# Dilated denominators inverted by two engines, in pieces of one bank

## What was changed

The denominators of banks 0 and 1 (the left half) are inverted by VectorE with its reciprocal, a bank at a time, and multiplied there. Those of banks 2 and 3 (the right half) stay with ScalarE, as ln and exp of 512 columns each, placed after other exps of the next head (after groups 6, 10, 14 and 18 instead of 2, 4, 6 and 8). GpSimd multiplies the right half. The semaphore of the output is split in two, and whoever waited for the whole waits for the half it needs.

```diff
--- before.py
+++ after.py
@@ -159,7 +159,7 @@
 
 LOOK = 4
 
-RDEN_AT = (2, 4, 6, 8)
+RDEN_AT = (6, 10, 14, 18)
 
 NEXP = 3
 
@@ -434,9 +434,9 @@
     s_vst, s_vsa = [sem("v_row_stored%d" % i) for i in range(4)], [sem("v_rows_a_stored%d" % i) for i in range(4)]
     s_vb, s_va, s_kc = [sem("v_b_loaded%d" % i) for i in range(4)], [sem("v_near_loaded%d" % i) for i in range(2)], [sem("k_mid_reordered"), sem("k_near_reordered")]
     s_vm = [[sem("v_mid%d_loaded%d" % (c, i)) for c in range(4)] for i in range(2)]
-    s_pv, s_att, s_atta = sem("pv_done"), sem("att_b_written"), sem("att_a_written")
+    s_pv, s_att, s_attn, s_attf = sem("pv_done"), sem("att_b_written"), sem("att_a_left_written"), sem("att_a_right_written")
     s_tr = [sem("h_transposed%d" % i) for i in range(2)]
-    s_ln, s_rdena = sem("log_den_a"), sem("rden_a_ready")
+    s_ln, s_rdena, s_recip = sem("log_den_a"), sem("rden_a_right_ready"), sem("rden_a_left_ready")
     s_drow, s_rrow, s_rst, s_rden = sem("den_row_gathered"), sem("den_row_inverted"), sem("rden_row_stored"), [sem("rden_spread%d" % e) for e in range(2)]
     s_wab, s_gw, s_wo = sem("w_ab_loaded"), [sem("w_gate_loaded%d" % c) for c in range(8)], sem("w_out_loaded")
     s_sig, s_mul, s_mg = sem("sigmoid_ready"), sem("gated"), sem("merged_ready")
@@ -481,7 +481,7 @@
 
     def att_written(s, mixer, h):
 
-        return (s_atta, s * 4 + h // 2 + 1) if mixer else (s_att, s * 8 + h + 1)
+        return (s_attf, s * 4 + h // 2 + 1) if mixer else (s_att, s * 8 + h + 1)
 
     def table_loaded(s, h):
 
@@ -698,7 +698,9 @@
                 if what in ("a", "b"):
                     x = int(what == "b")
                     if tcn == c == 0:
-                        pe.wait_ge(*att_written(s, 1 - x, 7))
+                        pe.wait_ge(*((s_att, s * 8 + 8) if x else (s_attn, s * 4 + 4)))
+                    if tcn == 2 and c == x == 0:
+                        pe.wait_ge(s_attf, s * 4 + 4)
                     for k in range(4):
                         i = pe.matmul(bank(b), lhsT=wab[:, x * 4096 + k * D + c * 128:x * 4096 + k * D + c * 128 + 128],
                                       rhs=att[1 - x][:, k * S + tcn * 512:k * S + tcn * 512 + 512], start=(k == 0), stop=(k == 3))
@@ -868,15 +870,15 @@
 
     def act_rden(act, s, hp, k):
 
-        half = den[:, k % 2 * 1024:k % 2 * 1024 + 1024]
+        b = 2 + k % 2
+        part = den[:, b * 512:b * 512 + 512]
         if k < 2:
             for e in range(2):
-                for b in (2 * k, 2 * k + 1):
-                    act.wait_ge(*freed(("acc", s, 1, 2 * hp + e, b)))
-            act.activation(out=half, in_=half, func=AF.Ln).then_inc(s_ln, 1)
+                act.wait_ge(*freed(("acc", s, 1, 2 * hp + e, b)))
+            act.activation(out=part, in_=part, func=AF.Ln).then_inc(s_ln, 1)
         else:
             act.wait_ge(s_ln, 2 * (s * 4 + hp) + k - 1)
-            act.activation(out=half, in_=half, func=AF.Exp, scale=-1.0).then_inc(s_rdena, 1)
+            act.activation(out=part, in_=part, func=AF.Exp, scale=-1.0).then_inc(s_rdena, 1)
 
     def act_mixer(act, s, mixer):
         if mixer == 1 and s == 0:
@@ -1146,16 +1148,24 @@
         dve.wait_ge(s_pv, group_index(s, 1, h * NG[1] + DONE[1][b]))
         if b == 0:
             if hp:
-                dve.wait_ge(*att_written(s, 1, 2 * hp - 2))
+                dve.wait_ge(s_attn, s * 4 + hp)
             else:
                 dve.wait_ge(*att_written(s, 0, 7))
+        if b == 2 and hp:
+            dve.wait_ge(s_attf, s * 4 + hp)
         for t, p0 in ((den, 64 - 64 * e), (num[hp % 2], 64 * e)):
             i = dve.tensor_copy(out=t[64 * e:64 * e + 64, b * 512:(b + 1) * 512], in_=bank(b, 0, 512, p0, 64))
         i.then_inc(s_free[b], 1)
 
     def dve_att_a(dve, s, hp):
-        dve.wait_ge(s_rdena, 2 * (s * 4 + hp + 1))
-        dve.tensor_tensor(out=att[1][:, hp * S:(hp + 1) * S], in0=num[hp % 2][:], in1=den[:], op=ALU.mult).then_inc(s_atta, 1)
+
+        for b in range(2):
+            part = den[:, b * 512:b * 512 + 512]
+            for e in range(2):
+                dve.wait_ge(*freed(("acc", s, 1, 2 * hp + e, b)))
+            dve.reciprocal(out=part, in_=part).then_inc(s_recip, 1)
+        dve.wait_ge(s_recip, 2 * (s * 4 + hp + 1))
+        dve.tensor_tensor(out=att[1][:, hp * S:hp * S + 1024], in0=num[hp % 2][:, 0:1024], in1=den[:, 0:1024], op=ALU.mult).then_inc(s_attn, 1)
 
     def dve_mixer(dve, s, mixer):
         if mixer == 0:
@@ -1410,12 +1420,18 @@
                 pool_late(pool, 11)
             if hp < 3:
                 pool_k_mid(pool, s, hp + 1)
+            pool_att_a(pool, s, hp - 1)
             if hp == 2:
 
                 pool.dma_start(out=wab[:], in_=wab_d.ap()).then_inc(s_wab, 16)
         pool.wait_ge(s_pv, group_index(s, 1, 6 * NG[1]))
         for c in range(5):
             pool.dma_start(out=gw[c][:], in_=wgate_d.ap()[c]).then_inc(s_gw[c], 16)
+
+    def pool_att_a(pool, s, hp):
+
+        pool.wait_ge(s_rdena, 2 * (s * 4 + hp + 1))
+        pool.tensor_tensor(out=att[1][:, hp * S + 1024:hp * S + 2048], in0=num[hp % 2][:, 1024:2048], in1=den[:, 1024:2048], op=ALU.mult).then_inc(s_attf, 1)
 
     def pool_k_mid(pool, s, hp):
         if hp >= 2:
@@ -1499,6 +1515,7 @@
             for c in (5, 6, 7):
                 pool.dma_start(out=gw[c][:], in_=wgate_d.ap()[c]).then_inc(s_gw[c], 16)
             pool.dma_start(out=wout[:], in_=wout_d.ap()).then_inc(s_wo, 16)
+            pool_att_a(pool, s, 3)
             pool_merge(pool, s)
             pool.wait_ge(*full(("b", s, 3, 7)))
             for j in range(3):
@@ -1665,7 +1682,8 @@
 
     def sp_merge(sp, s):
 
-        sp.wait_ge(*att_written(s, 1, 7))
+        sp.wait_ge(s_attn, s * 4 + 4)
+        sp.wait_ge(s_attf, s * 4 + 4)
         for i in range(2):
             sp.wait_ge(s_parst[i], 48 * 6)
         for t, part in ((g1t, 2), (b2t, 3), (a2t, 4)):
```

## The program it belongs to

```python
DILATED_PATTERNS = ((128, 1), (512, 4), (2048, 16))
...
    for window, dil in DILATED_PATTERNS:
        half = window // (2 * dil)
...
        o, lse = _banded_window_attention(to_res(q), to_res(k), to_res(v), half)
...
    w = jax.nn.softmax(jnp.stack(lses), axis=0)
    out = jnp.einsum("pbsh,pbshd->bshd", w, jnp.stack(outs).astype(jnp.float32))
...
    merged = jax.nn.sigmoid(ga) * ya + jax.nn.sigmoid(gb) * yb
    return jnp.einsum("bsd,de->bse", merged, w_out)
```

## The kernel as it stood

| what | value |
|---|---|
| times of three runs | 3299.79, 3680.74, 3656.03 us (median 3656.03) |
| the profiled execution: its time; its span | 3298.46 us; 3296.9 us (cores 3281.0 to 3296.9) |
| granted TensorE clock, all cores | 0.989 to 0.990 |
| busy: PE, DVE, ACT, POOL | 3101.4 (94%), 1806.6 (55%), 1447.9 (44%), 713.9 (22%) us |
| ACT ln and exp of denominators, 128x1024 | 24 and 24, mean 1055 and 1061 ns |
| ACT sigmoid, 128x512 | 192, mean 597 ns |
| DVE multiply by inverted denominators, 128x2048 | 12, mean 2293 ns |
| DVE copy out of PSUM, 64x512 | 2 x 96, mean 689 ns |
| POOL multiply in the FFN, 128x1024 | 132, mean 2353 ns |

### Its profile

The page is one execution under the profiler, slowest core; times in us unless marked ns, Lnnn a source line. Parts: engine busy times, 40 slices in busy tenths (PEclk is TensorE's granted clock), DMA queues, the critical chain, the costliest instruction groups (busy, mean ns, idle before and its releaser), DMA issues.

```text
span 3296.9 us, 52756 instructions; the slowest of 8 cores (3281.0 to 3296.9 us)
## 1 busy us (share of the span) xinstructions
PE 3101.4 (94%) x18692; PEld 1605.0 (49%) x18692; DVE 1806.6 (55%) x2431; ACT 1447.9 (44%) x1946; POOL 713.9 (22%) x454
## 2 busy tenths in 40 slices
PE   2878899989999999999998999999998999899999
PEld 1444584444444445467444444444547644444444
DVE  3422345667776643245567777564233457777732
ACT  3443473344444325467334444332636533444421
POOL 0223220013332011322002333101223101233300
PEclk9989999999999999999999999999999999999999
DMA  7884655442424783346444241576524634342142
GB/s 171 174 163 108 137 106 133 92 116 38 90 39 90 210 216 98 84 111 120 118 93 100 45 84 33 136 215 176 119 75 109 153 71 106 68 77 52 26 128 103
DMA packets 234638, 361.14 MB, mean 110 GB/s; under 512 B 163968, under 2 KB 176784, under 8 KB 227344
## 3 DMA queue, kind: packets, MB, share of 16 engines
q1 hardware_dynamic: 213072, 240.59, 26.7%
q0 software_dynamic: 20736, 116.04, 20.2%
q10 hardware_dynamic: 576, 1.12, 0.1%
HBM read 373.71 MB, written 76.75 MB: 137 GB/s over the span
## 4 chain that ended last, share of the span: by engine, by line
PE 72%; DMA 13%; DVE 5%; ACT 4%; issue 3%; POOL 1%; SPq 0%; DVEq 0%; ACTq 0%; POOLq 0%
PE ps L740 26%; PE ps L584 10%; PE ps L710 10%; PE ps L703 5%; DMA x_next<-x 5%; PE ps L688 4%; PE ps L776 4%; PE ps L611 3%; PE ps L641 3%; PE ps L613 3%; PE ps L572 3%; DMA stat<-sums 1%; DVE ps L1069 1%; DMA w_ada<-w_ada 1%; ACT squares L822 1%
## 5 line engine op out<-in xcount | busy, mean ns | idle before, releaser
L740 PE MATMUL ps<-hT,w_up 128*128 128x512 bf16 x4224 | 918.1, 380 | 12.3 <-DVE t_val L1260 8.1
L740 PEld LDWEIGHTS ps<-hT,w_up 128*128 128x128 bf16 x4224 | 413.2, 98 | 511.7 <-issue 19.0
L867 ACT ACTIVATE exp<-ps 128x1024 bf16<-128x1024 f32 (+7 forms) x432 | 381.7, 890 | 184.3 <-PE ps L613 163.5
L1260 DVE SCALAR_TENSOR_TENSOR t_val<-ps,spt,t_val 128x384 f32<-128x384 f32 (+3 forms) x528 | 359.9, 744 | 175.1 <-ACT t_val L967 168.2
L1313 POOL TENSOR_TENSOR gT<-t_gate,t_val 128x1024 bf16<-128x1024 f32 x132 | 308.5, 2353 | 435.1 <-DVE t_gate L1260 402.0
L776 PE MATMUL ps<-w_down,gT 128*128 128x512 bf16 x1824 | 394.3, 379 | 5.6 <-DMA w_down<-w_down 4.6
L1260 DVE SCALAR_TENSOR_TENSOR t_gate<-ps,spt,t_gate 128x384 f32<-128x384 f32 (+3 forms) x528 | 359.7, 744 | 26.6 <-ACT t_gate L967 19.7
L710 PE MATMUL ps<-hT,w_gate 128*128 128x512 bf16 x1536 | 346.2, 379 | 0.0
L584 PE MATMUL ps<-hT,w_qk 128*128 128x512 bf16 x1536 | 332.5, 379 | 1.8 <-DMA w_qk<-w_qkv 1.8
L776 PEld LDWEIGHTS ps<-w_down,gT 128*128 128x128 bf16 x1824 | 178.2, 98 | 221.7 <-issue 7.4
L967 ACT ACTIVATE t_gate<-ps,spt 128x1024 f32<-128x1024 f32 x132 | 158.8, 1207 | 216.9 <-POOL gT L1313 175.4
(11 more groups left out here) (186 smaller groups left out, 3610.0 us busy)
## 6 DMA issues: line engine op xcount, KB each, us to landing
w_up<-w_up POOLq DMA_DIRECT2D x66, 512.0 KB, 5.9
x_merge<-x SPq DMA_DIRECT2D x48, 512.0 KB, 5.3
x<-x_merge SPq DMA_DIRECT2D x48, 512.0 KB, 2.7
x<-x SPq DMA_DIRECT2D x48, 512.0 KB, 3.7
y<-x SPq DMA_DIRECT2D x48, 512.0 KB, 4.4
x_next<-x SPq DMA_DIRECT2D x32, 512.0 KB, 5.1
rden<-rden_rows SPq DMA_DIRECT2D x24, 512.0 KB, 6.8
w_gate<-w_gate POOLq DMA_DIRECT2D x24, 512.0 KB, 9.9
```

Source lines behind the costliest of these rows:

```text
L740: i = pe.matmul(bank(4 * half + tcn), lhsT=wup[u % 3][:, half * 1024 + k * 128:half * 1024 + k * 128 + 128], rhs=hT[:, k * S + tcn * 512:k ...
L867: act.activation(out=tap(expb[p % NEXP], 1024, 0, [(512, 2), (1, cols)]), in_=bankap(b, 0, [(512, 2), (1, cols)]), func=AF.Exp, scale=0.12 ...
L1260: return dve.scalar_tensor_tensor(out=t[:, lo:hi], in0=bank(b, src, hi - lo), scalar=w, in1=t[:, lo:hi], op0=ALU.mult, op1=ALU.add)
```

## Forecast, written ahead of the run

TensorE, busy 94% of the span, was taken to set the dilated mixer's pace, ScalarE close behind. From 3,298.5 us, minus 9 us of exp waits, plus 3 us at the sequence ends: 3,292 us, range 3,278 to 3,308.

## Timing with the edit

The edit hardly moved the run time (-0.27%).

The changed kernel takes 0.9973 of the time of before (95% interval 0.9961 to 0.9985), median 3288.11 us. The profiled execution took 3290.44 us; its slowest core spans 3288.9 us (before 3296.9), and the mean of the eight cores, worked out from their spans, fell from 3288.1 to 3275.6. Some executions of either kernel ran at a lower granted clock and lie up to 17% above the others, so that plain medians, of before above all (3656.03 and later 3367.1 us), say little; all ratios leave those executions out.

The account below looks back on a forecast made before the run.

Parts of the forecast that it names:

- Only this can be won: Dilated mixer: old inversions cost TensorE only part of its exp waits, 16.4 us in 38 places; 9 us would vanish.
- VectorE's work fits between two pairs: Dilated mixer: reciprocals 6.8 us plus half multiply 1.15, 8.0 in all, fit barely in 8.8 us between two pairs' copies.
- 3 us lost at the three ends: After each sequence's last pair: no wait for the left half, but VectorE's gating starts 2.5 us later; 1 us per sequence.
- GpSimd as idle and free: Dilated mixer: GpSimd multiplies 1,024 columns in 2.35 us and is idle at that point.

## Review

### Why the prediction was right or wrong

The time came out close to the forecast: 3288.11 us measured, 3,292 predicted, and 0.9973 of before against a forecast of 0.998. This was in good part luck. The sum had two terms, and both were too unfavourable: 9 us of gain where 16.5 were won, and 3 us of loss where 0.6 were lost. What brought the total back were losses of 5.1 us that the sum did not have, and a slowest core that gained less than the mean one.

**Main cause, as measured.** The kernel gained because ScalarE no longer holds TensorE up in the heads in which it inverts denominators. Before, four 1.06 us activations stood between the exps of heads 2, 4 and 6, and such a head took 14.45 us in the second and third sequences, against 12.5 for a head without them; now, in the second and third sequences, five of six such heads take 12.5 to 12.6. Nine such heads gave 16.5 us in the mean of the eight cores. Shorter pieces and their spreading both count in such a head. With half-size pieces in the old, bunched places such a head took 13.13 us: the shorter pieces give 1.3 us a head and the spreading 0.6; that kernel took 0.9978 of before (0.9966 to 0.9990), an interval that overlaps the 0.9973 of the changed one (0.9961 to 0.9985). With full-size pieces spread out and no work for VectorE or GpSimd, the time was 1.0003 of before: heads 2, 4 and 6 fell to 13.3-13.6 us, but the multiply then waited for the last piece, VectorE copied the banks late, and the heads behind them rose from 12.5 to 13.6.

**Step that failed: "Only this can be won".** The prediction took TensorE's waits for exp, 16.4 us over the run, as all that the old inversions could cost, and estimated that 9 of them would vanish. The row fell by 9.8 us, to 6.6, so the estimate of the row was good; but the heads gained 16.5, as much as the whole row held. The row of waits was too small a measure. In one slow head it listed 1.3 us, while the head was 1.9 us longer than its neighbour; TensorE's busy time in it was 13.09 us against 12.50 for the same work, so part of the waiting stood in the busy column. The length of a head with and without the pieces, 14.45 against 12.5 us in the trace of before, would have given 9 x 1.95 = 17.6 us. With the half-size pieces in the old places the row was as blind: it was 6.5 us, as low as that of the changed kernel, while heads 2, 4 and 6 were still 0.6 us longer.

**Step that held in the second and third sequences: VectorE's work fits between two pairs.** A reciprocal of 512 columns was put at 3.4 us from the 158 ns of one column and the 253 of sixteen; it took 3.32, and both with the multiply 7.9 instead of 8.0. The slope over fifteen columns carried over to 512. The Trainium skill, VectorE: DVE Perf Modes, section First, the fixed hardware budget, says that the reciprocal is an iterative divide with a repeat count of 8, not one pass; the trace agrees in kind, 6.5 ns a column against 1.2 for the multiply. What the prediction left out is that the room of 8.8 us was measured in a head of 14.4 us. As heads shrink to 12.5 the room shrinks too: VectorE is now busy for 12.23 of 12.50 us, and its copies start late. In the first sequence this costs time, since VectorE also finishes modulation columns there. In head 3 of that sequence TensorE's waits over 405.8 to 423.2 us (core 0), and VectorE's instructions that end the first of them, are

```profile
PE ps L611 <- DVE mod_col L1044: 1.0, 1, 1.0
PE ps L611 <- ACT mod_row L804: 0.9, 1, 0.9
```

```profile
412.20 0.68 DVE L1157 COPY sums<-ps 64x512 f32<-64x512 f32 x1
412.81 0.15 DVE L1044 TENSOR_TENSOR mod_col<-ps,spt 128x12 f32<-128x12 f32 x1
```

The modulation column stands behind eight copies of banks in one row (from 407.23). Before, the first of these waits was not there, and that head was 2.2 us shorter. Not all of the 2.2 us is waiting. On the four cores that kept the full clock the head took 15.8 to 16.0 us, against 14.6 before; on the four others 17.4 to 17.7, as the granted clock fell to 0.50 behind the two waits (core 0):

```profile
413.20:416.60 3.40, 3.40 (x19) 2.60 (x19) 0.04 (x1) 0.96 (x2) 0.00 (x0) 0.50 0.00 0
```

The columns are the stretch, its length, the busy times of TensorE, of its weight loads, of VectorE, ScalarE and GpSimd, then the granted clock, the DMA share and GB/s. So about 1.4 us of the mean are the longer waiting and 0.8 the clock. With nothing inverted on VectorE, but its copies late because the last piece was, that head took 16.5 us too; with the changed kernel's work on VectorE but heads 2, 4 and 6 0.6 to 1.0 us longer, as the pieces stood bunched, it took 15.1. This fits the shrunken room as the cause; no run took VectorE's lateness away alone.

**Step mis-sized: 3 us lost at the three ends.** VectorE's later start at the merge was put at 1 us per sequence. Each merge lost 0.04 to 0.28 us, 0.6 in all. The left half was ready 7.9 us after the last copy and TensorE reached it 12.37 us into the merge, against 12.08 before. The margin is thin all the same: with one more multiply of 1.23 us put on VectorE there, each merge lost 1.3 us, in a wait of 1.43.

**Term not foreseen: GpSimd's order.** The prediction took GpSimd as idle and free. Its new multiplies, which wait for ScalarE's last piece, were put ahead of its issues of the merge's weights, and w_ab, a load of 2 MB, moved from 6.5 us into head 4 to 3.7 us into head 5, and the first w_gate loads by the same way from head 6 into head 7 (core 0, second sequence). That burst of w_ab then met TensorE's next instruction load. On seven of eight cores head 5 of the second sequence grew from 12.5 to 14.2-16.4 us, with an idle gap of 1.36 to 1.91 us in the middle of a run of matmuls that waits for no other engine. On two of the seven the granted clock then fell to 0.50 for 3.4 us, and these are the two heads of 16.3 us. With the weight loads put back first that head took 13.15 us on average and heads 1 to 7 of the three sequences together 2.8 us less; the kernel took 0.9949 of before (0.9929 to 0.9969). On three cores a smaller gap, 0.81 to 1.08 us, stayed. That the late instruction load is what holds TensorE is inferred, from 32 cores of four kernels: on the 17 with a gap at this place, 0.26 to 2.18 us long, the load starts 8.0 to 10.1 us into the head and TensorE goes on 2.2 to 2.6 us after that start; on 14 of the 15 others the load starts by 7.8 us, and on the last, at 8.6, TensorE was late itself. The Trainium skill, Runtime: NRT & Kernel Launch, section Instruction fetch mechanics, says that each engine's sequencer refills its instruction memory over its own DMA queue in blocks of 16 KiB, and that the cost of this is mostly hidden. The trace agrees on the blocks (16,384 bytes, mostly 0.9 to 1.3 us each); in this head it was not hidden.

**Mean and slowest core.** In the profiled executions the mean of the cores gained 12.5 us and the slowest 8.0; the ratio, 0.27%, is some 9 us. The forecast of 6.5 us did not ask which core is the slowest. A first head of a dilated mixer scatters by up to 7 us between cores (in the second sequence the four longest, 16.3 to 19.1 us, are those in which the granted clock fell to 0.50 for 3.4 to 6.8 us), and the rest of the span, outside these mixers, by 14; what makes a core the slowest stays open.

### What to carry to other kernels

When a side task is threaded into the queue of an engine that paces another, take its price from the length of a stage with and without the task, not from the row of waits: the row here held 1.3 us of 1.9. A stage that the change makes longer needs a look at the granted clock as well as at its waits: on six occasions here a part of the loss was a lower clock behind about 2 us of idle time. Making the pieces smaller and spreading them both pay, but a later last piece delays whoever needs the buffer; free the buffers that are wanted first on another engine, and spread only the rest. Where an instruction that waits is put into the program of an engine that also issues transfers, put it behind the issues, or the transfers move and meet something else.

### What the runs showed of the hardware

A reciprocal on VectorE costs 6.5 ns a column at 512 columns (3,323 ns), nearly five times a copy of as many columns out of PSUM (689 ns). TensorE can stand for 0.3 to 2.2 us in the middle of a run of matmuls, with no wait on any engine, when its 16 KB instruction load starts late in a stretch where the DMA engines carry a weight load of 2 MB; it showed on seven cores of eight, and with the weight load issued earlier on three. TensorE's granted clock can fall to 0.50 for 3.4 us shortly behind such a stop: behind 1.91 us of idle time it did on two cores and did not on two others. That the instruction load is the cause of the stop is inferred from its times.
